# Halo's turned weights as columns of the first head's values, squares on VectorE and TensorE, norm behind the next scores' first product

## The diff under test

The first head's values run with 12 more columns, which hold the halo's turned weights; the halo has no values of its own. The squares of the 8 chunks go into more buffers, VectorE makes five pair sums, and TensorE sums three of them over the partitions in between the first tile's products; GpSimd has no part in it. The gains and the 5 columns for that sum are loaded apart from the other vectors and constants. In the list of pieces, the norm stands behind the first product of the next scores, the second turn behind the first product of the second half's scores, and two products of scores stand between it and the values.

```diff
-        sq_sum = [c1.take("squares_sum", T), kvT[:, 0]]
+        squares_sum = c1.take("squares_sum", T)
         ROWS_AT = c1.at
         rstd_rows = c1.take("rstd_rows", CW3)
         sums = [c1.take(f"window_sum{i}", LW) for i in range(2)]
-        sq_new = [pring[0][:, 0:T], pring[1][:, 0:T]]
+        sq = [squares_sum, kvT[:, 0], kvT[:, 1], kvT[:, 2], pring[0][:, 0:T], pring[1][:, 0:T]]
+        sq += [sq[1], sq[2]]
+
+
+        SUMS_OF = [(0, 1), (0, 2), (3, 4), (3, 5), (6, 7)]
+        SUM_FOLLOWS = {3: (0, 2), 6: (3, 4), 7: (6, 5)}
...
-                        sp.dma_start(vecs, I["vectors"]).then_inc(s_vec, 16)
+                        sp.dma_start(vecs[:, 0:KD], I["vectors"][:, 0:KD]).then_inc(s_gain, 16)
                         load_weights(sp, 0)
-                sp.dma_start(con, I["c_const"]).then_inc(s_con, 16)
+                    if k == 1:
+                        sp.dma_start(con[:, 0:5], I["c_const"][:, 0:5]).then_inc(s_pick, 16)
+                sp.dma_start(vecs[:, KD:], I["vectors"][:, KD:]).then_inc(s_vec, 16)
+                sp.dma_start(con[:, 5:], I["c_const"][:, 5:]).then_inc(s_con, 16)
                 load_weights(sp, 2)
...
-                for k in range(2, KD, 2):
-                    pool.wait_ge(x_sq, k + 1)
-                    if k >= 4:
-                        pool.wait_ge(x_acc[0], k // 2 - 1)
-                    nc.gpsimd.tensor_tensor(sq_sum[0], sq_sum[0], sq_new[0], ALU.add).then_inc(x_acc[0], 1)
...
+                        if k not in SUM_FOLLOWS:
+                            continue
+                        x, added = SUM_FOLLOWS[k]
+                        pe.wait_ge(s_pick, 16)
+                        pe.wait_ge(x_add, added)
                         for c, (t0, n) in enumerate(CH):
                             last = pe.matmul(bank_of("sum", 0, 0)[0:3, 0:n], C("pick_chunk")[:, 2 - c:5 - c],
-                                             sq_sum[a][:, t0:t0 + n], start=(a == 0 and c == 0),
-                                             stop=(a == 1 and c == 2))
+                                             sq[x][:, t0:t0 + n], start=(x == 0 and c == 0), stop=(x == 6 and c == 2))
                     last.then_inc(x_sum, 1)
+                    pe.wait_ge(s_con, 16)
+                    pe.wait_ge(s_vec, 16)
...
-                    if k >= 4:
-                        act.wait_ge(x_acc[k % 2], k // 2 - 1)
-                    nc.scalar.activation((sq_sum if k < 2 else sq_new)[k % 2], xraw[:, k], ACT.Square).then_inc(x_sq, 1)
+                    if k >= 6:
+                        act.wait_ge(x_add, k - 5)
+                    nc.scalar.activation(sq[k], xraw[:, k], ACT.Square).then_inc(x_sq, 1)
                     nc.scalar.activation(xn[0][:, k], xraw[:, k], ACT.Copy, scale=vec("norm_mix_g", k)
...
-                    if k >= 3 and k % 2:
-                        dve.wait_ge(x_sq, k + 1)
-                        if k >= 5:
-                            dve.wait_ge(x_acc[1], k // 2 - 1)
-                        dve.tensor_tensor(sq_sum[1], sq_sum[1], sq_new[1], ALU.add).then_inc(x_acc[1], 1)
+                    for n, (a, b) in enumerate(SUMS_OF):
+                        if b == k:
+                            dve.wait_ge(x_sq, k + 1)
+                            if n:
+                                dve.wait_ge(x_add, n)
+                            dve.tensor_tensor(sq[a], sq[a], sq[b], ALU.add).then_inc(x_add, 1)
                 split_lo(1)
...
-        hmask, mask, weightsT = (lay(x, KEYS_AT + i * SEQ, SEQ) for i, x in enumerate(("halo_mask", "mask", "weightsT")))
+        hmask, mask = (lay(x, KEYS_AT + i * SEQ, SEQ) for i, x in enumerate(("halo_mask", "mask")))
+        VW = P + H * HALO
+        weightsT = lay("weightsT", KEYS_AT + 2 * SEQ, SEQ // P * VW)
...
-        for it in range(NIT + 1):
-            if it < NIT:
-                side += [("scores", it, 0)]
-            if it:
-                side += [("norm", it - 1, 0), ("turn", it - 1, 0)]
-            if it < NIT:
-                side += [("scores", it, 1)]
-            if it:
-                side += [("turn", it - 1, 1), ("values", it - 1, 0)]
-            if it < NIT:
-                side += [("exp", it, 0)]
-            if it:
-                side += [("values", it - 1, 1)]
-
-
         PARTS = {"d_scores": 3, "d_values": 2, "scores": 3, "values": 2}
         LENGTH = {"norm": 0, "exp": 0, "d_sums": 1, "d_turn": 1, "turn": 1.5, "uv": 0.5}
-        pieces = []
-        for what, it, g in side:
-            for x in range(PARTS.get(what, 1)):
-                pieces.append((what, it, g, x))
-                if (what, g, x) == ("scores", 0, 0) and it >= 3:
-                    pieces.append(("uv", it - 2, 0, 0))
+        pieces = [(what, it, g, x) for what, it, g in side for x in range(PARTS[what] if what in PARTS else 1)]
+        for it in range(NIT + 1):
+            first, second, between = [], [], [("turn", it - 1, 0, 0)] if it else []
+            if it < NIT:
+                first, second = ([("scores", it, half, x) for x in range(3)] for half in range(2))
+            pieces += first[:1]
+            if it >= 3:
+                pieces += [("uv", it - 2, 0, 0)]
+            if it:
+                pieces += [("norm", it - 1, 0, 0)]
+            pieces += first[1:] + between + second[:1]
+            if it:
+                pieces += [("turn", it - 1, 1, 0)]
+            pieces += second[1:]
+            if it:
+                pieces += [("values", it - 1, 0, x) for x in range(2) if it > 1]
+            if it < NIT:
+                pieces += [("exp", it, 0, 0)]
+            if it:
+                pieces += [("values", it - 1, 1, x) for x in range(2) if it > 1]
...
+        def turned_columns(it):
+            return slice(0, P) if it else slice(P, VW)
...
             elif what == "turn":
                 pe.wait_ge(a_norm, it + 1)
-                if it and not half:
-                    pe.wait_ge(a_ocp, it)
-                    if it > 1:
-                        pe.wait_ge(v_att, it - 1)
+                if it > 1 and not half:
+                    pe.wait_ge(a_ocp, it - 1)
+                    pe.wait_ge(v_att, it - 1)
+                elif it and not half:
+                    pe.wait_ge(a_cp, 2)
                 elif half:
                     pe.wait_ge(a_cp, 2 * it + 1)
                 for y in range(4):
@@ -1679,14 +1693,15 @@
                     pe.wait_ge(a_cp, 2 * it + 2)
                 for k in (half,):
                     for b in range(4 * x, 4 * x + 4):
-                        last = pe.matmul(TURNS[:, k * P:k * P + n], nat[:, b, k * P:(k + 1) * P], probT[:, b, 0:n],
+                        w = VW if it == 1 else P
+                        last = pe.matmul(TURNS[:, k * VW:k * VW + w], nat[:, b, k * P:(k + 1) * P], probT[:, b, 0:w],
                                          start=(b == 0), stop=(b == SEQ // P - 1))
                 if x == half == 1:
                     last.then_inc(a_o, 1)
             elif what == "uv":
                 f, m = (it - 1) % 2, (it - 1) // 2
                 pe.wait_ge(s_uv, 16)
-                pe.wait_ge(a_ocp, it + 1)
+                pe.wait_ge(a_ocp, it)
                 for k in range(2):
...
             elif what == "turn":
                 act.wait_ge(a_t, 2 * it + half + 1)
-                if it and not half:
-                    act.wait_ge(a_o, it)
-                nc.scalar.copy(probT[:, 4 * half:4 * half + 4, 0:n], tiled(TURNS, 4)[:, :, 0:n]).then_inc(a_cp, 1)
+                if it > 1 and not half:
+                    act.wait_ge(a_o, it - 1)
+                nc.scalar.copy(probT[:, 4 * half:4 * half + 4, turned_columns(it)], tiled(TURNS, 4)[:, :, 0:n]
+                               ).then_inc(a_cp, 1)
             elif what == "values" and half:
-                act.wait_ge(a_o, it + 1)
+                act.wait_ge(a_o, it)
                 for k in range(2):
-                    src = TURNS[:, k * P:k * P + n]
-                    ins = nc.scalar.copy(own_of(it, o_lat[:, k]), src if it else tiled(src, H))
+                    ins = nc.scalar.copy(own_of(it, o_lat[:, k]), TURNS[:, k * VW:k * VW + P])
+                    if it == 1:
+                        ins = nc.scalar.copy(own_of(0, o_lat[:, k]), tiled(TURNS[:, k * VW + P:(k + 1) * VW], H))
                 ins.then_inc(a_ocp, 1)
...
-                parts("scores", b, 1)
+                side_pe(pe, "scores", b, 1, 0)
+                parts("turn", a, 1)
+                side_pe(pe, "scores", b, 1, 1)
+                side_pe(pe, "scores", b, 1, 2)
                 pe.wait_ge(v_sq, 1)
                 pe.matmul(PS[4][:, 0:3 * NO], C("head_ones"), ysq.rearrange("p m t -> p (m t)"), start=True, stop=True
                           ).then_inc(v_var, 1)
-                parts("turn", a, 1)
                 parts("values", a, 0)
```

(47 more changed lines are left out.)

## The computation

```python
def rmsnorm(x, g):
    xf = x.astype(jnp.float32)
    y = xf * lax.rsqrt(jnp.mean(xf * xf, axis=-1, keepdims=True) + NORM_EPS)
    return (y * g.astype(jnp.float32)).astype(x.dtype)
...
xn = rmsnorm(x, p['g_mix'])              # x: 1024 positions x 1024
proj = xn @ p['w_in']                    # split into RWKV-7 | latent attention | pooling
...
sc = (q_lat @ ckv.T + q_rope @ kr.T) * scale      # 6 heads, latent rank 256, rope 32
sc = jnp.where(pos[None, :] <= qp[:, None], sc, -jnp.inf)
pr = jax.nn.softmax(sc, axis=-1)
o_lat = pr @ ckv                                  # then @ w_uv, per head
...
x = x + jnp.concatenate([ya, yb, yc], axis=-1) @ p['w_out']
x = x + conv_ffn(rmsnorm(x, p['g_ffn']), conv_prev, p)
```

## Baseline

| | |
|---|---|
| time, median of 3 runs | 753.02 us (745.99 to 768.39) |
| time of the profiled execution | 745.45 us |
| its span on the slowest core (core 0) | 743.2 us |
| spans of the cores | 714.3 to 743.2 us |
| TensorE busy | 677.4 us, 91% |
| VectorE busy | 316.7 us, 43% |
| ScalarE busy | 167.0 us, 22% |
| GpSimd busy | 82.1 us, 11% |
| TensorE's first product | at 12.81 us |
| TensorE busy from 0 to 20, 20 to 30, 30 to 60 us | 6.99, 5.26, 28.25 us |
| TensorE busy from 60 to 100 us | 40.00 us |
| a VectorE scaling of L1036, most of them | 0.29 us |

### One profiled run, no edit

The page is one execution under the profiler, slowest core; times in us unless marked ns, Lnnn a source line. Parts: engine busy times, 40 slices in busy tenths (PEclk is TensorE's granted clock), DMA queues, the critical chain, the costliest instruction groups (busy, mean ns, idle before and its releaser), DMA issues. The chain is left out here.

```text
span 743.2 us, 15197 instructions; the slowest of 8 cores (714.3 to 743.2 us)
## 1 busy us (share of the span) xinstructions
PE 677.4 (91%) x6622; PEld 544.0 (73%) x6622; DVE 316.7 (43%) x697; ACT 167.0 (22%) x319; POOL 82.1 (11%) x158
## 2 busy tenths in 40 slices
PE   2699999999898898889989899998999889999996
PEld 2588787889665654468647757775876889999995
DVE  4827335555597422144245424442333234444202
ACT  6413222110344121123003201221233321111001
POOL 1310001100180223310200000000000001111000
PEclk9999999999955889779999959997899989999999
DMA  8521111121220112221320000000005799999700
GB/s 245 185 74 58 57 58 57 56 80 46 58 64 2 34 34 65 64 60 29 117 91 3 2 1 2 3 2 2 1 1 164 217 323 293 278 278 322 268 1 31
DMA packets 20266, 69.19 MB, mean 93 GB/s; under 512 B 3624, under 2 KB 4491, under 8 KB 20201
## 3 DMA queue, kind: packets, MB, share of 16 engines
q1 hardware_dynamic: 17513, 59.31, 25.5%
q0 software_dynamic: 2688, 8.92, 4.1%
HBM read 67.21 MB, written 1.01 MB: 92 GB/s over the span
## 5 line engine op out<-in xcount | busy, mean ns | idle before, releaser
L243 PE MATMUL bank<-normed_hi,w_in_hi 128*128 128x344 f32 x240 | 81.1, 338 | 19.5 <-DVE w_in_lo L870 12.8
L2061 PE MATMUL bank<-ffn_in,ffn_w 128*128 128x140 f32 (+1 forms) x704 | 85.5, 285 | 1.9 <-DVE ffn_in L2157 1.9
L2061 PEld LDWEIGHTS bank<-ffn_in,ffn_w 128*128 128x128 f32 x704 | 85.2, 193 | 2.1 <-DVE ffn_in L2157 2.1
L245 PE MATMUL bank<-normed_lo,w_in_hi 128*128 128x344 f32 x240 | 78.3, 326 | 0.0
L244 PE MATMUL bank<-normed_hi,w_in_lo 128*128 128x344 f32 x240 | 78.3, 326 | 0.0
L243 PEld LDWEIGHTS bank<-normed_hi,w_in_hi 128*128 128x128 f32 x240 | 46.5, 194 | 29.4 <-DVE w_in_lo L870 12.8
L244 PEld LDWEIGHTS bank<-normed_hi,w_in_lo 128*128 128x128 f32 x240 | 46.5, 194 | 0.0
L245 PEld LDWEIGHTS bank<-normed_lo,w_in_hi 128*128 128x128 f32 x240 | 46.5, 194 | 0.0
L1660 PE MATMUL bank<-latentsT,queries_catT 128*128 128x512 f32 x72 | 45.6, 724 | 0.0
L2061 PE MATMUL bank<-inner,ffn_w 128*128 128x138 f32 x352 | 41.7, 280 | 0.0
L2061 PEld LDWEIGHTS bank<-inner,ffn_w 128*128 128x128 f32 x352 | 41.6, 190 | 0.0
(11 more groups left out here) (300 smaller groups left out, 1103.0 us busy)
## 6 DMA issues: line engine op xcount, KB each, us to landing
ffn_w<-in_w_up SPq DMA_DIRECT2D x44, 512.0 KB, 5.6
ffn_w<-in_w_down SPq DMA_DIRECT2D x16, 704.0 KB, 9.6
w_in_raw<-in_w_in SPq DMA_DIRECT2D x21, 512.0 KB, 5.4
xT_raw<-in_xT SPq DMA_DIRECT2D x8, 516.0 KB, 12.4
ffn_w<-in_w_out SPq DMA_DIRECT2D x8, 512.0 KB, 7.8
constants<-in_c_const SPq DMA_DIRECT2D x1, 631.5 KB, 17.9
residual<-in_x_own SPq DMA_DIRECT2D x1, 560.0 KB, 12.1
out_y<-y_out SPq DMA_DIRECT2D x2, 276.0 KB
```

Source lines behind the costliest of these rows:

```text
L243: pe.matmul(out, w[0], x[0], start=first, stop=False)
L245: return pe.matmul(out, w[0], x[1], start=False, stop=last)
L2061: last = pe.matmul(bank[:, 0:n], w[:, k], v, start=(k == 0 and half == 0), stop=(k == blocks_of(x) - 1 and (kind != "down" or half == 1)))
```

## On the chip

The edit saved 4.9% of the run time.

The changed kernel took 710.51 us (median of 4 runs, 709.03 to 739.08), the kernel before 750.54 us beside it (median of 4, 745.99 to 768.39): a ratio of 0.9505, 95% interval 0.9454 to 0.9555. The ratio leaves out executions in which one die of the chip ran slow, such as the 739.08 us; the medians don't.

A forecast was written before the change was run, and what follows sets the result against it. TensorE, busy for 91% of the span, was taken as the bound; 7.5 us (opening) + 3.7 us (halo's values) + 7 us (waits) made 18 us less, hence 735 us, from 722 to 747 us.

The forecast's parts named there:

- The opening: Kernel start, up to the first tile and the squares' sum: ends 8 us earlier without GpSimd's sums, counted as 7.5 us.
- The start: In the opening: work runs from 9.4 us on, as the gains no longer wait for all the vectors.
- The halo's values: Attention stretch: four pieces of 1.06 us go, some 4 us, less 0.3 us for wider products; 3.7 us in the sum.
- The 12 more columns: Attention stretch: 12 more columns on 16 products, put at a cost of 0.3 us.
- The waits: Attention stretch: TensorE's waits of 8.6 and 2.3 us mostly go, the recurrence takes some back; 7 of 10.9 us gained.
- The forecast's strongest way to the other side: Attention stretch: recurrence sets the pace, removed waits become its own, lower clock eats the opening's gain; about 757 us.

## Looking back

### Why the prediction fell short

The forecast was 735 us, from 722 to 747 us; the kernel took 710.51 us. Its direction and the places of the gain were right, its size was half: the waits were put too low, and the granted clock was put at nothing.

**The main cause of the outcome** is that TensorE no longer stands still for the norm in the attention stretch (from the prompt's first scores to its last values), and that with it the clock falls less there. With the old order of the pieces put back alone (the norm behind the whole first half's scores, the second turn right ahead of the values), the stretch took 202.0 us and the kernel 746.24 us. With that old order and only the norm moved ahead of the mask's addition on VectorE, the products on TensorE being the same, the stretch took 185.4 us and the kernel 717.63 us. From before to after the stretch became 25.0 us shorter, averaged over the cores: 10.9 us of TensorE's idle time, 8.9 us of the clock's loss (an estimate: 1 minus the granted clock, times the length), and the rest, 5.2 us, is mainly the halo's products. With the opening's 7.5 us that is all of the 32.0 us by which the mean span of the cores fell (729.6 to 697.6 us; the other pieces nearly cancel). The few us more in the time of the slowest core are not traced to a place.

**The opening** was forecast at 7.5 us by letting VectorE do all the sums without GpSimd beside it. That term was right: the narrow tile behind the sum began 7.5 us earlier on average, and with the old opening put back alone the kernel took 718.82 us, 8.3 us more. The reason fits too: the scaling that took 2.45 us beside a GpSimd sum takes 0.29 us. But loads, buffers and sums were only ever changed together, so how much each gives is not shown. The start was not as reckoned: VectorE began at 7.99 us and not at 9.4 us, but then waited 2.36 us for the second chunk. That these two nearly cancelled was luck.

**The halo's values** were forecast at 3.7 us. With its own values put back alone the kernel took 716.71 us, 6 us more, with intervals that overlap; the size was about right. The 12 more columns cost 0.5 us where 0.3 us were put (32 instructions of 296 against 281 ns). What wasn't foreseen is that this edit brings a new wait of 2.0 us ahead of the prompt's first scores, with a fall of the clock around it, while the fall behind the halo's values goes.

**The waits** of 8.6 us for the norm and 2.3 us for the turned weights were forecast to give 7 us, because the recurrence would take some back. This step failed on the small side: none of those waits is left, the idle time in the stretch fell by 10.9 us on average, and the waits for VectorE's steps of the recurrence are 2.6 us in all.

**The term that was missing** is the clock. The forecast named a lower granted clock only as a danger, and priced a wait at its own length. In the kernel before, the granted clock fell to 0.50 (1.2 GHz) at least twice in this stretch on seven of the eight cores, once in or behind the halo's 12-column values and once, later, behind a window in which TensorE was busy for only 4.15 of 6 us. Behind such a wait two products of scores took 1.92 us instead of 1.12 us, and the clock's loss was 13.1 us in all. After, it was 4.2 us. That the waits cause the later fall was shown by filling them: with 30 transposes of a constant put ahead of the norm's waits of the kernel before, nothing else changed, that fall was on no core, the loss was 5.7 us, and the time went from 750.55 to 740.08 us. A wait doesn't bring a fall each time: with the norm alone moved ahead, all 8 cores have the same wait of 1.3 us for the recurrence, and on two of them the clock fell behind it. The Trainium skill's "TensorE: Matmul & The Clock Gate", section "HAM oscillation — how this bites in real kernels", tells of gaps in which the array idles, its return to half clock and the cold work behind them; the trace agrees in this, with 1.12 us for two products of scores ahead of a wait of 1.84 us and 1.92 us for two behind it. In the rows here no single wait for the norm was longer than 1.85 us, and small products of the recurrence stand beside it.

**The forecast's strongest way to the other side**, that the recurrence sets the pace and turns every removed wait into one of its own, hardly came about: such waits in the stretch are 2.6 us after the change and 1.8 us before, each on the slowest core.

What stays open: the parts taken out one at a time cost 36, 8 and 6 us, more than the 37 us of the whole. With the old order and the new opening, leaving out the halo's values brought nothing (746.24 us with, 737.16 us without that edit; 202.0 and 203.1 us in the stretch); its clock's loss was 20.3 against 12.3 us, and two cores were slow even in the piece ahead of decoding. How much of that is the edit's and how much chance can't be said from one profile of each.

### What to carry to other kernels

Where TensorE is the bottleneck and the rows show its clock falling behind short waits, price such a wait at its own length and the slow products behind it: here 10.9 us of idle time went together with 8.9 us of clock. Put the step of another engine that a product waits for one or two products ahead, in that engine's own order; TensorE's order needn't change for it (185.4 against 202.0 us for the stretch, 717.63 against 746.24 us for the kernel). And where the wait can't be removed, filling it with throwaway products is a quick test of whether the clock is what it costs, and may pay by itself (740.08 against 750.55 us).

### What was unexpected of the hardware

- The clock falls also while TensorE counts as busy all the time. With the halo's own values, TensorE was busy for 6.00 of 6.00 us in three windows on end, with 12-column and 64x64 products, and the granted clock went from 1.00 over 0.71 to 0.50. So it isn't idle time alone that brings it down. The changed kernel, without those 12-column products, keeps a clock of 1.00 there.
- Added work made a kernel faster: 2,576 products in the attention stretch took 198.0 us where 2,546 took 206.6 us on the same core number.
- In the scores of decoding one die (four cores) was slower than the other in every profile: 72.7 against 57.6 us after the change, with TensorE idle for 8.4 against 1.5 us. Which die goes with the chip: the four kernels profiled on one chip had it on cores 4 to 7, the two on another chip on cores 0 to 3. The slowest core, and so the time, was on the die with the longer decoding in most of them; why was not looked into.
